# Token gather in an expert layer: one f32 copy and f32 products in place of two rounded parts

**Trace summary.** The page is one execution under the profiler, slowest core; times in us unless marked ns, Lnnn a source line. Parts: engine busy times, 40 slices in busy tenths (PEclk is TensorE's granted clock), DMA queues, the critical chain, the costliest instruction groups (busy, mean ns, idle before and its releaser), DMA issues.

```text
span 681.0 us, 9688 instructions
## 1 busy us (share of the span) xinstructions
PE 649.0 (95%) x3506; PEld 331.3 (49%) x3506; DVE 306.7 (45%) x797; ACT 164.5 (24%) x403; POOL 74.7 (11%) x102
## 2 busy tenths in 40 slices
PE   6999999999999999999699999999999999999984
PEld 3478454635445444444255855555544444444422
DVE  1357773744453332223152976556454233332313
ACT  2013452312221111113121054241211122221111
POOL 1045423000000000000010662220000000000000
PEclk9999999999999999999999999999999999999997
DMA  8991196289999999999999507933999999999994
GB/s 330 430 423 79 69 426 258 78 325 394 403 425 423 426 424 425 430 418 421 406 422 431 221 1 294 383 140 141 419 388 394 429 425 421 428 422 423 421 414 167
DMA packets 30082, 234.95 MB, mean 345 GB/s; under 512 B 3344, under 2 KB 3984, under 8 KB 8912
## 3 DMA queue, kind: packets, MB, share of 16 engines
q1 hardware_dynamic: 30032, 234.29, 83.8%
HBM read 233.23 MB, written 1.05 MB: 344 GB/s over the span
## 4 chain that ended last, share of the span: by engine, by line
PE 75%; DMA 14%; SPq 4%; DVE 4%; issue 2%; POOL 0%; DVEq 0%; ACT 0%; POOLq 0%
PE bank L820 22%; DMA ring<-experts 12%; PE bank L849 9%; PE bank L679 7%; PE bank L578 7%; PE bank L786 7%; PE bank L592 6%; PE bank L876 4%; PE bank L606 4%; SPq L432 2%; DMA ring<-w_in 2%; PE bank L834 1%; PE bank L858 1%; PE bank L807 1%; PE bank L527 1%
## 5 line engine op out<-in xcount | busy, mean ns | idle before, releaser
L820 PE MATMUL bank<-ring,tokens 128*64 128x512 f32 (+1 forms) x768 | 142.4, 595 | 0.0
L1469 DVE TENSOR_SCALAR slot_home<-bank 128x256 fp32r<-128x256 f32 x26 | 11.0, 424 | 157.0 <-PE bank L836 157.0
L820 PE MATMUL bank<-gate_up_slot,tokens 128*64 128x512 f32 (+1 forms) x160 | 71.0, 595 | 3.6 <-DMA ring<-experts 3.6
L820 PEld LDWEIGHTS bank<-ring,tokens 128*64 128x64 f32 (+1 forms) x768 | 41.2, 123 | 67.3 <-issue 67.2
L820 PE MATMUL bank<-slot,tokens 128*64 128x512 f32 (+1 forms) x160 | 71.1, 595 | 0.0
L849 PE MATMUL bank<-ring,act_turned 128*64 128x512 f32 (+1 forms) x352 | 65.7, 597 | 0.9 <-ACT act_turned L1756 0.9
L786 PE MATMUL bank<-selection,token_parts 128*128 128x256 f32 x448 | 65.9, 292 | 0.0
L786 PEld LDWEIGHTS bank<-selection,token_parts 128*128 128x128 f32 x448 | 56.6, 190 | 18.2 <-issue 18.0
L1756 ACT COPY act_turned<-bank 128x256 f32<-128x256 f32 x26 | 9.7, 372 | 226.0 <-PE bank L836 226.0
L679 PE MATMUL bank<-area,hT 128*128 128x512 f32 x128 | 59.7, 604 | 1.0 <-DVE x L1233 1.0
L578 PE MATMUL bank<-ring,hT 128*128 128x512 f32 x128 | 56.8, 600 | 1.6 <-DMA ring<-w_in 1.4
(11 more groups left out here) (276 smaller groups left out, 867.9 us busy)
## 6 DMA issues: line engine op xcount, KB each, us to landing
ring<-experts SPq DMA_DIRECT2D x80, 1024.0 KB, 15.5
ring<-experts SPq DMA_DIRECT2D x24, 2048.0 KB, 21.2
ring<-w_in SPq DMA_DIRECT2D x15, 1152.0 KB, 19.3
slot<-experts SPq DMA_DIRECT2D x16, 1024.0 KB, 17.8
gate_up_slot<-experts SPq DMA_DIRECT2D x6, 2048.0 KB, 19.7
slot<-experts SPq DMA_DIRECT2D x6, 2048.0 KB, 20.9
area<-w_out SPq DMA_DIRECT2D x2, 4096.0 KB, 32.0
hT<-experts SPq DMA_DIRECT2D x8, 1024.0 KB, 20.4
```

The lines of the kernel that those rows point to most:

```text
L820: mm = pe.matmul(bank[0][c:c + w, :], xT[:, p.par, k, p.off + c:p.off + c + w], up_w[slot_of(j)][:, k * 2 * FF:(k + 1) * 2 * FF], start=False,
L1469: dve.tensor_scalar(home[:, :], bank[2][:, 0:SEQ], 0.0, None, ALU.is_gt).then_inc(home_ok.sem, 1)
```

**Starting point.**

- time, median of 3 runs: 682.3 us (682.25 to 683.72)
- the profiled execution: 682.82 us, span 681.0 us
- PE (TensorE matmuls) busy: 649.0 us, 95%
- PEld (weight loads) busy: 331.3 us
- DVE (VectorE) busy: 306.7 us, 45%
- ACT (ScalarE) busy: 164.5 us, 24%
- POOL (GpSimd) busy: 74.7 us
- gather products, line 786: 448 products, 65.9 us busy, mean 292 ns
- hardware DMA queue: 234.29 MB, 83.8% of 16 engines' span
- HBM read, mean over the span: 344 GB/s

**Task.**

```python
t = rms_norm(x, norm2_g)                                  # (256, 1024), f32
logits = t @ router_w + router_b                          # (256, 32)
top_val, top_idx = lax.top_k(logits, 4)
gates = softmax(top_val)
for e in range(32):                                       # as blocks of rows, each of one expert
    rows = tokens that chose e
    gu = t[rows] @ w_gate_up[e] + b_gate_up[e]            # (n, 512)
    gate, up = minimum(gu[:, :256], 7), clip(gu[:, 256:], -7, 7)
    act = (up + 1) * gate * sigmoid(1.702 * gate)
    y[rows] += gates[rows, e] * (act @ w_down[e] + b_down[e])
x = x + y
```

**Modification.** x is normalised once, to f32, by ScalarE; VectorE's remainder is gone. The selection is f32, and each gathered tile takes two f32 products in place of four float32r products. Each wait on one of the two parts becomes a wait on the one copy. A tile that nothing uses keeps the memory's layout. In the job's gather the moving operand is 128 columns, no longer written twice.

```diff
-        xs2 = sb("token_parts", 2, TT, D, dt=F32R)
-        sm = sb("selection", 2, TT, SEQ, dt=F32R)
+        xs = sb("normalised_x", TT, D)
+        sb("mixing_only_a", TT, D)
+        sm = sb("selection", 2, TT, SEQ)
...
                         for t in range(TT):
-                            for n in range(2):
-                                mm = pe.matmul(bank[b][:, dt * SEQ:dt * SEQ + SEQ], xs2[:, n, t, k * P:k * P + P],
-                                               sm[:, par or 0, t, :], start=(t == 0 and n == 0),
-                                               stop=(t == 1 and n == 1))
+                            mm = pe.matmul(bank[b][:, dt * SEQ:dt * SEQ + SEQ], xs[:, t, k * P:k * P + P],
+                                           sm[:, par or 0, t, :], start=(t == 0), stop=(t == 1))
...
-                pe.wait_ge(*x0_ok.at(l, 2))
-                pe.wait_ge(*x1_ok.at(l, 2))
+                pe.wait_ge(*xs_ok.at(l, 2))
                 pe.wait_ge(*sm_ok.at(l, 1))
                 for c in range(4):
                     gather(0, None, c, b=c)
                     if c == 1:
                         turn_gates()
-                        pe.wait_ge(*x1_ok.at(l, 3))
...
-                def rest_of_tokens(t, cols):
-                    dve.wait_ge(*x0_ok.at(l, t + 1))
-                    return dve.scalar_tensor_tensor(xs2[:, 1, t, cols], x[:, t, cols], rstd[:, 2 + t:3 + t],
-                                                    xs2[:, 0, t, cols], ALU.mult, ALU.subtract)
-
...
-                rest_of_tokens(0, slice(0, D)).then_inc(x1_ok.sem, 1)
...
-                rest_of_tokens(1, slice(0, D // 2)).then_inc(x1_ok.sem, 1)
...
                 select(0)
-                rest_of_tokens(1, slice(D // 2, D)).then_inc(x1_ok.sem, 1)
                 gate_steps()
...
-                def first_part(t):
+                def normalised(t):
                     act.wait_ge(*rstd_ok.at(l, 3 + t))
-                    act.activation(xs2[:, 0, t, :], x[:, t, :], ACT.Copy, scale=rstd[:, 2 + t:3 + t]).then_inc(x0_ok.sem, 1)
+                    act.activation(xs[:, t, :], x[:, t, :], ACT.Copy, scale=rstd[:, 2 + t:3 + t]).then_inc(xs_ok.sem, 1)
```

More of the change, by code:

```diff
@@ L313, in build @@
         gT_ps, gT_ok = counter("gates_transposed", 1), counter("gatesT_copied", 1)
-        x0_ok, x1_ok = counter("x_first_part", 2), counter("x_second_part", 3)
+        xs_ok = counter("x_normalised", 2)
         bsrc_in, brow_ok = counter("b_gate_up_landed", 16), counter("bias_rows_steps", 6)
@@ L985, in gather_job @@
                         for t in range(TT):
[L986 to L990, removed]
+                            mm = pe.matmul(bank[3][:, dt * SEQ:dt * SEQ + P], xs[:, t, k * P:k * P + P], sm[:, 1, t, 0:P],
+                                           start=(t == 0), stop=(t == 1))
                     mm.then_inc(job_gth.sem, 1)
@@ L1371, in spread_gates @@
                             src, dst = (a.rearrange("p t (e s) -> p t e s", e=n) for a in (src, dst))
-                            ins = dve.tensor_tensor(dst, src.bitcast(F32),
+                            ins = dve.tensor_tensor(dst, src,
                                                     of[:, :, gr.e0:gr.e0 + n].unsqueeze(3).broadcast_to([P, TT, n, w]), ALU.mult)
@@ L1375, in spread_gates @@
                         for s, c, w in gr.spans:
-                            ins = dve.tensor_tensor(dst[:, :, c:c + w], src[:, :, c:c + w].bitcast(F32),
+                            ins = dve.tensor_tensor(dst[:, :, c:c + w], src[:, :, c:c + w],
                                                     of[:, :, s:s + 1].broadcast_to([P, TT, w]), ALU.mult)
@@ L1565, in spread_job @@
                     for t in range(TT):
-                        dve.tensor_scalar(gm[:, 1, t, 0:P], sm[:, 1, t, 0:P].bitcast(F32), halfg_p[:, t, bass.ds(e, 1)], None,
+                        dve.tensor_scalar(gm[:, 1, t, 0:P], sm[:, 1, t, 0:P], halfg_p[:, t, bass.ds(e, 1)], None,
                                           ALU.mult)
@@ L1731, in _ @@
                 x_turned(0, 2)
-                first_part(0)
+                normalised(0)
                 half_squares(0)
@@ L1736, in _ @@
                 x_turned(1, 2)
-                first_part(1)
+                normalised(1)
                 act.wait_ge(*rt.at(l, 9))
```

**Outcome.** Run time went up by 5.2%.

The changed kernel takes 718.66 us (median of 4 runs, 717.16 to 719.09) against 683.01 us for the kernel before in the same session: a ratio of 1.0518, 95% interval 1.0494 to 1.0541. It is 35.7 us slower. The profiled execution took 718.3 us with a span of 716.5 us.

A forecast was written before the change was run, and what follows sets the result against it. Expert transfers were taken as the tighter limit in the expert phase. Savings of 0.37 us (first gather) and 0.36 us (second batch) gave about 0.75 us a layer, 1.5 us in all: 680.8 us, 8 in 10 between 678.6 and 682.4.

The forecast's parts named there:

- The step that failed: Gather on TensorE: a plain f32 product, 128x128 against 256 columns, was claimed to advance every 20.72/96 = 0.216 us.
- the 0.86 us forecast: Gather unit on TensorE: four f32 products were to take 0.86 us, 0.09 us less than the 0.95 us before.
- The way to the other side: Gather: f32 product can't overlap its neighbour, costs 379 ns; unit 1.52 us, kernel about 694 us; chance of slower 0.06.
- TensorE has little slack against the transfers, and the transfers set the pace after the start: Expert phase: transfers are the tighter limit, so most of the 5 us of TensorE saved over 56 units is lost waiting.
- The slack of some 0.5 us a turn: Expert phase: TensorE's spare time per turn, set against 1.14 us more a turn if f32 products can't overlap.
- VectorE's remainder does not gate the gather: Before the gather: VectorE's two half remainders of 0.75 us disappear, but the gather starts when 14 filler products end.
- Slots come free earlier, and the dip in the DMA rate near 166 us narrows: Start of expert phase: slots free about 0.7 us earlier, saturated stretch starts earlier, dip to 202 and 317 GB/s narrows.
- The gather ahead of the first group: First gather of a layer on TensorE: claimed to shorten by 32 x 0.119 - 16 x 0.216 = 0.37 us.
- The turn of 15.36 us: Expert phase: TensorE's chain was said to advance 15.36 us per turn of two experts, 175.98 to 191.33 us.

**Why the prediction was wrong.**

Forecast were 680.8 us (678.6 to 682.4) and a small gain. Measured were 718.66 us, 35.7 us slower, and outside the range.

**The main cause.** A plain f32 product of 128x128 weights against 256 columns costs TensorE 0.43 us, and a float32r product of the same shape costs 0.12 us. The gather went from eight float32r products to four f32 products per unit, so a unit, the eight or four products that fill one bank, went from 0.95 us to 1.73 us. In 56 units that is 43.7 us, and TensorE's busy time rose by 43.4 us. With the kernel before and these products changed alone, VectorE's work left as it was, the kernel took 717.88 us (one run; the changed kernel's four lie between 717.16 and 719.09 us). That is the whole loss.

The trace shows the cost as a pair of matmul instructions for each f32 product, 0.216 us apart. "FP8 and Floating Point Precision" of the Trainium skill, section TensorE Precision Notes, states that true FP32 takes four passes through the array, while the reduced form reads 4-byte values and truncates them. If a pass cost what a float32r product does, an f32 product would by that page's factor be 4 x 0.119 = 0.48 us, an estimate; the trace agrees nearly, with 0.43 us against 0.119 us, a factor of 3.6.

**The step that failed: a plain f32 product of the same shape advances every 20.72/96 = 0.216 us.** The 0.216 us is right for one record of the trace and wrong for one product of the program. The row that it was taken from, the projection on line 592, has 192 records over two layers, where the source's loops make 96 products (in the one layer that was read, 96 records of 48 products). The distance per product is 2 x 20.72/96 = 0.43 us. The gather's own row before had 448 records for 448 products, so both counts were to be had from the page and the source. With this one term put right the unit is 1.73 us in place of the 0.86 us forecast, and no gain is left to be limited.

**The way to the other side.** It was priced at 694 us with a chance of 6%, by the idea that an f32 product might not overlap its neighbours and cost its full 379 ns. The side was right and the mechanism was not: the records do overlap, 0.216 us apart at a mean length of 384 ns, and there are twice as many of them. The price was too low for its own condition, too. Units of 1.52 us add 31.9 us in 56 units; less the 7.9 us that TensorE had to spare, that is about 706 us, an estimate. The 694 us come near 20 turns at 1.14 - 0.5 = 0.64 us and leave out the 16 units that lie outside these turns.

**TensorE has little slack against the transfers, and the transfers set the pace after the start.** This held for the kernel before and for a shorter gather, not for the changed kernel, and it explains why 43.4 us became 35.5 us in the span. The kernel before stood a little on the transfers' side: TensorE waited 6.1 us for expert weights there, and none after. TensorE's idle time in all fell by 7.9 us, and the rest of the added work went straight into the time. The slack of some 0.5 us a turn, for which the forecast named no row, comes near: 7.9 us over the 20 turns that hold two units are 0.4 us. Two other sizes of the gather show the bend. With a unit of 1.43 us (twelve float32r products) the kernel took 701.45 us in its one run, so 26.7 us of added work cost 18.7 us. From there to the f32 products, 16.8 us more cost 16.4 us. With a unit of 0.47 us (four float32r products, the remainder left out) 26.9 us less work gave only 4.0 us (678.69 us, ratio 0.9949, interval 0.993 to 0.9968). A gain in the gather would indeed have been mostly lost, as forecast; a loss was not.

**VectorE's remainder does not gate the gather.** This held. With the remainder removed and the eight float32r products kept, the ratio was 1.0006 (0.9987 to 1.0026).

**Slots come free earlier, and the dip in the DMA rate near 166 us narrows.** This failed along with the product's price, in the opposite direction: TensorE's second and third groups began at 145.7 and 166.1 us, where it was 143.4 and 160.6 us, so slots came free later and the dip deepened from 202 and 317 GB/s to 38 and 0 GB/s. The mechanism itself holds where the gather really is shorter: with it at four float32r products per unit the dip is gone (421 and 437 GB/s), and the last expert load of the second layer landed at 656.6 us in place of 660.6 us, which is the 4.0 us that this kernel gained.

**Smaller readings.** The gather ahead of the first group was to shorten by 32 x 0.119 - 16 x 0.216 us, which is 0.35 and not 0.37 us; it grew from 3.83 to 6.92 us. The turn of 15.36 us was called one of two experts; the one that was read is of a group of four, and groups of two take as long on TensorE (7.02 us of gate and up products against 7.00 us). Neither changes the outcome.

**What to carry to other kernels.**

Before one row's time prices another product, divide the records of its row by the products that the source issues: here one f32 product is two records and 3.6 times a float32r product of the same shape, so halving the number of products by going from split float32r parts to plain f32 is a loss of 1.8 times. When an engine and the transfers are nearly level, the price of a change is one-sided: added time shows almost in full once the small slack is gone (43.4 us of TensorE cost 35.5 us here), removed time is mostly given back (26.9 us brought 4.0 us). Such a balance makes the two signs of an error in a term very unequal, and the range around a forecast should be wider on the slow side.

**What the runs showed of the hardware.**

- One f32 product of 128x128 weights stands in the trace as two matmul instructions with two weight loads. At 256 columns they lie 0.216 us apart; float32r products lie 0.119 us apart, and each is one record.
- A wait can cost TensorE more than its length. With the gather at four float32r products per unit, TensorE was busy for only 1.26 of 5 us while it waited for weights, then the granted clock of the next 5 us was 0.66 (a part of them at the lower of the two levels, 1.2 and 2.4 GHz), and the gate and up products of a group that followed (32 products, 64 records) took 8.57 us in place of 7.00 us. The second layer shows it again, with 8.46 us.
- It does not happen each time. The kernel after has the same chain of waits at the end of both layers, with TensorE idle for 2.2 us in one piece each time; the rows are the stretches around them (stretch, its us, engines, PEclk, DMA share, GB/s):

```profile
350.00:355.00 5.00, 2.60 (x12) 1.11 (x16) 1.79 (x5) 1.26 (x4) 0.00 (x0) 0.68 1.04 421
355.00:360.00 5.00, 5.00 (x46) 1.89 (x39) 1.24 (x2) 1.43 (x3) 0.00 (x0) 0.64 1.01 424
...
700.00:705.00 5.00, 2.35 (x20) 0.68 (x12) 1.98 (x5) 0.79 (x2) 0.00 (x0) 1.00 0.81 302
705.00:710.00 5.00, 4.95 (x55) 2.65 (x56) 1.81 (x5) 2.11 (x5) 0.00 (x0) 1.00 0.01 2
```

In the first layer the clock fell and the last group's down products took 6.14 us; in the second TensorE was busy even less, the clock stayed at 1.00 and they took 3.65 us. What decides between the two is open. The 2.5 us between them are more than the 1.9 us over which the four runs of this kernel spread.
